# A routed-expert block and a dilated-attention block on one core: raw rows turned before their norms, and a twelfth weight slot

**Profiler page.** The page is one execution under the profiler, slowest core; times in us unless marked ns, Lnnn a source line. Parts: engine busy times, 40 slices in busy tenths (PEclk is TensorE's granted clock), DMA queues, the critical chain, the costliest instruction groups (busy, mean ns, idle before and its releaser), DMA issues.

```text
span 1337.8 us, 12093 instructions
## 1 busy us (share of the span) xinstructions
PE 1117.2 (84%) x5319; PEld 696.7 (52%) x5319; DVE 253.9 (19%) x585; ACT 179.3 (13%) x354; POOL 18.3 (1%) x47
## 2 busy tenths in 40 slices
PE   6989999898965666465575679999999889999997
PEld 2778988765422212121231234444688648888643
DVE  4233243423110000000000041101353310000000
ACT  2213325101100000000000031111333010000000
POOL 1000000000000000000000010000000000000000
PEclk9989999997977867787787889999999989999999
DMA  8732334484799999999999995336223334453200
GB/s 299 243 126 91 110 108 163 185 319 184 309 428 427 429 425 427 430 426 428 428 429 427 394 348 182 126 126 219 90 101 126 126 108 146 139 178 137 95 16 16
DMA packets 89631, 318.31 MB, mean 238 GB/s; under 512 B 8684, under 2 KB 34392, under 8 KB 78824
## 3 DMA queue, kind: packets, MB, share of 16 engines
q1 hardware_dynamic: 81536, 313.53, 59.9%
q10 hardware_dynamic: 8040, 3.96, 1.1%
HBM read 316.43 MB, written 1.05 MB: 237 GB/s over the span
## 4 chain that ended last, share of the span: by engine, by line
PE 69%; DMA 23%; DVE 3%; ACT 2%; SPq 1%; issue 1%; ACTq 0%; POOL 0%; POOLq 0%; DVEq 0%
PE bank L537 13%; PE bank L961 12%; PE bank L528 11%; PE bank L651 10%; PE bank L708 5%; DMA ring<-in_w_gate 5%; DMA ring<-in_w_up 5%; DMA ring<-in_w_down 4%; PE bank L859 4%; DMA arena<-in_w_gate 4%; DMA arena<-in_w_down 3%; DMA arena<-in_w_up 2%; PE bank L941 2%; PE bank L636 2%; PE bank L746 2%; SPq L310 1%
## 5 line engine op out<-in xcount | busy, mean ns | idle before, releaser
L708 PE MATMUL bank<-ring,arena 128*32 128x512 f32 x512 | 128.0, 733 | 61.3 <-DMA ring<-in_w_up 27.7
L537 PE MATMUL bank<-ring,arena 128*128 128x512 f32 (+1 forms) x400 | 175.4, 598 | 1.6 <-DVE arena L1278 1.6
L708 PE MATMUL bank<-arena 128*32 128x512 f32 x384 | 128.0, 738 | 55.7 <-DMA ring<-in_w_gate 21.2
L528 PE MATMUL bank<-arena,ring 128*128 128x256 f32 (+1 forms) x704 | 157.8, 386 | 1.2 <-DVE arena L1360 1.2
L961 PE MATMUL bank<-arena,ring 128*128 128x256 f32 x704 | 154.7, 383 | 0.8 <-DVE arena L1278 0.8
L528 PEld LDWEIGHTS bank<-arena,ring 128*128 128x128 f32 x704 | 134.6, 192 | 23.0 <-DVE arena L1360 1.5
L961 PEld LDWEIGHTS bank<-arena,ring 128*128 128x128 f32 x704 | 135.5, 193 | 20.0 <-DVE arena L1278 1.2
L651 PE MATMUL bank<-ring,arena 128*128 128x512 f32 x304 | 131.2, 593 | 6.5 <-DVE arena L1470 5.4
L537 PEld LDWEIGHTS bank<-ring,arena 128*128 128x128 f32 (+1 forms) x400 | 73.9, 187 | 97.1 <-issue 94.6
L651 PEld LDWEIGHTS bank<-ring,arena 128*128 128x128 f32 x304 | 57.5, 190 | 78.8 <-issue 78.8
L708 PEld LDWEIGHTS bank<-ring,arena 128*32 128x32 f32 x512 | 31.8, 132 | 113.3 <-issue 113.3
(11 more groups left out here) (273 smaller groups left out, 871.2 us busy)
## 6 DMA issues: line engine op xcount, KB each, us to landing
ring<-in_w_in SPq DMA_DIRECT2D x27, 2048.0 KB, 9.2
ring<-in_w_up SPq DMA_DIRECT2D x20, 2048.0 KB, 35.0
ring<-in_w_gate SPq DMA_DIRECT2D x16, 2048.0 KB, 34.8
arena<-in_w_gate SPq DMA_DIRECT2D x16, 2048.0 KB, 33.9
ring<-in_w_down SPq DMA_DIRECT2D x14, 2048.0 KB, 32.6
arena<-in_w_down SPq DMA_DIRECT2D x14, 2048.0 KB, 35.5
arena<-in_w_up SPq DMA_DIRECT2D x12, 2048.0 KB, 32.8
ring<-in_w_ffn_gate SPq DMA_DIRECT2D x11, 1024.0 KB, 5.3
```

Of the source, the lines that this page charges most:

```text
L528: last = mm(b[:, 0:n], w3(s, KC)[:, k, m * P:(m + 1) * P], hn[:, k, lo:lo + n], start=(k == 0), stop=(k == KC - 1))
L537: last = mm(b[0:n, :], hn[:, k, lo:lo + n], w3(s, KC)[:, k, :], start=(k == 0), stop=(k == KC - 1))
L708: last = mm(bank[b][e * CAP:(e + 1) * CAP, :], xgT[:, k, e * CAP:(e + 1) * CAP], w[e][:, k, :], start=(k == 0), stop=(k == KC - 1))
```

**Timings so far.**

| | before |
|---|---|
| median of three runs | 1340.3 us (1337.79 to 1340.61) |
| profiled execution, its own time | 1339.59 us |
| span of the profile | 1337.8 us |
| PE busy | 1117.2 us (84%) |
| DVE busy | 253.9 us (19%) |
| ACT busy | 179.3 us (13%) |
| HBM read | 316.43 MB |
| chain that ended last | PE 69%, DMA 23%, DVE 3%, ACT 2% |

**Computes.**

```python
# first block: hn = rmsnorm(h, norm1_g), h = 16 meta rows and 256 rows of x
proj = hn @ w_in                                   # 1024 x 6144
o_a = hgrn2_branch(q_pre, f_pre, i_pre, og_pre, lb, hg_norm_g)
o_b = rglru_branch(lx, ly, conv_w, conv_b, w_r, b_r, w_i, b_i, lam)
merged = sigmoid(ga) * (o_a @ w_up_a) + sigmoid(gb) * (o_b @ w_up_b)
h = h + merged @ w_out
# experts: hf = rmsnorm(h, norm2_g)
g_sel = argmax(hf @ w_group + b_group)             # one of 4 groups
top_vals, top_idx = top_k(exp_logits[g_sel], 2)    # 2 of its 8 experts
y = (silu(xb @ w_gate[e]) * (xb @ w_up[e])) @ w_down[e]   # 1024 -> 512 -> 1024
x = rmsnorm(h + out, final_g)[:, 16:]
# second block
h = rmsnorm_2(x, norm1_g_2)
proj = h @ w_in_2                                  # q, k, v of 3 groups, uv, two gates
merged = gate_a * (attn @ w_proj_attn) + gate_b * (sgu @ w_proj_sgu)
x = x + merged @ w_out_2
h2 = rmsnorm_2(x, norm2_g_2)
x = x + (silu(h2 @ w_ffn_gate) * (h2 @ w_ffn_up)) @ w_ffn_down
return rmsnorm_2(x, final_g_2)
```

**Patch.**

- Start: x is loaded by SyncE's queue ahead of the weights, whose first unit comes in two halves; the weights no longer wait until the parameters have been issued. TensorE transposes raw x; VectorE scales the columns by norm1_g alone. The first unit is projected from these raw columns, and the row factor is applied when the result is taken from the bank. The factors are spread over all partitions by a product with ones, to make the normed columns for the other units. The 16 meta rows are projected in four column strips of 32.
- The step that forms the recurrent states is cut in pieces and placed between the columns of the fourth and fifth units; half of unit gb0 comes ahead of the LRU gates; both merges and the out projections are ordered so that they start on finished parts.
- Router: the raw sum h is turned and scaled by norm2_g, the first tile within the out projection, with half of its logits there; the row factor is applied to the logits. ScalarE, not TensorE, puts h into the banks that collect the experts' rows. Fewer VectorE steps choose.
- Slots: a twelfth slot (`extra`), which no earlier unit uses, is the first of the experts' order; the second block begins with slot 0.
- Second block: the raw sum is turned, its first half before the last expert unit, and scaled by final_g times norm1_g_2; the product of both row factors is applied as q, k and v of the first group are taken from the banks, and multiplied into the columns for the later units.

```diff
-NSLOT = 11
-MOE_SLOTS = [0, 1, 6, 7, 8, 2, 3, 9, 4, 5, 10]
-B2_SLOTS = [4, 5, 0, 1, 2, 3]
+NSLOT = 12
+MOE_SLOTS = [11, 0, 1, 6, 7, 8, 2, 3, 9, 4, 5, 10]
+B2_SLOTS = [0, 1, 2, 3, 4, 5]
...
-            sp.wait_ge(S("params_issued"), 1)
+            for t in range(NT):
+                sp.dma_start(h[:, t, :], A["x"][0, t * P:(t + 1) * P, :]).then_inc(S(f"x_in{t + 1}"), 16)
...
+            for t in range(NT):
+                pe.wait_ge(S(f"x_in{t + 1}"), 16)
+                for half in range(2):
+                    for c in range(4):
+                        k = 4 * half + c
+                        last = tr(bank[2 * t + half][:, c * P:(c + 1) * P], h[:, t, k * P:(k + 1) * P], ident[:, :])
+                    last.then_inc(S("x_turned"), 1)
...
+            def project_meta(s):
+
+                b = out_bank()
+                for k in range(0, KC, 4):
+                    for c in range(4):
+                        last = mm(b[32 * c:32 * c + 32, :], hnT[:, k + c, 0:32], w3(s, KC)[:, k + c, :],
+                                  start=(k == 0), stop=(k == 4))
...
+            s3 = take1(3)
+            project_cols(s3, hnT, 0, TT, (0, 1))
+            turn_k(0)
+            project_cols(s3, hnT, 0, TT, (2, 3))
+            turn_k(1)
+            s4 = take1(4)
+            project_cols(s4, hnT, 0, TT, (0,))
+            kv(0)
+            kv(1)
+            project_cols(s4, hnT, 0, TT, (1, 2, 3))
...
+            out_projection(take1, 16, mT, "merged", 0, KC, lambda: turn_raw(0), lambda: logits(0, range(0, 4)))
+            logits(0, range(4, 6))
+            turn_raw(1)
+            logits(0, range(6, 8))
+            logits(1, range(KC))
...
-                link(v.tensor_tensor(scratch, vals, vmax.to_broadcast([P, 2, n]), ALU.is_lt))
-                link(v.scalar_tensor_tensor(out=scratch, in0=scratch, scalar=1000.0, in1=io, op0=ALU.mult, op1=ALU.add))
+                for t in range(NT):
+                    last = v.scalar_tensor_tensor(out=scratch[:, t, :], in0=vals[:, t, :], scalar=vmax[:, t, :],
+                                                  in1=order64[:, 0:n], op0=ALU.is_lt, op1=ALU.add)
...
-            turn_rows(((0, P), (1, P)), "n3", [xn2[:, 0, :], xn2[:, 1, :]], 2)
-            pe.wait_ge(S("norm_done"), 2 * ROWS["n3"] + 4)
+            s0 = take2(0)
+            b0, b1 = out_bank(), out_bank()
+            pe.wait_ge(S("raw_done"), 2)
+            steps(s0, b0, 0, (0, 1))
+            turn_half(1)
+            steps(s0, b0, 0, (2, 3))
+            steps(s0, b1, 1, (0, 1, 2, 3))
+            pe.wait_ge(S("raw_done"), 3)
+            steps(s0, b0, 0, (4, 5, 6, 7)).then_inc(S("projected"), 1)
...
             for n in range(11):
-                if n == 7:
+                if n == 2:
                     pe.wait_ge(S("classed"), 1)
...
+                if n == 0:
+                    dve.wait_ge(S("s_spread"), 1)
+                    link(v.tensor_copy(sbc, bank[7][:, 0:T]))
+                    for k in range(KC):
+                        last = v.tensor_tensor(hn2c[:, k, :].rearrange("p (c j a) -> p c j a", c=4, j=4),
+                                               hn2[:, k, :].rearrange("p (a j c) -> p c j a", j=4, c=4),
+                                               sbc.rearrange("p (a j c) -> p c j a", j=4, c=4), ALU.mult)
+                    last.then_inc(S("classed"), 1)
```

More of the change, by code:

```diff
@@ L290, in build @@
         pdt = cst[:, 40:48]
+        gains3 = cst[:, 56:64]
+        g2c = cst[:, 48:56]
         def w3(s, k):
@@ L521, in out_bank, with project_cols @@
                 return bank[n % 4]
-            def project_cols(s, hn, lo, n):
-                for m in range(4):
+            def project_cols(s, hn, lo, n, ms=range(4)):
+                for m in ms:
                     b = out_bank()
@@ L539, in project_rows, with turn_meta @@
                     last.then_inc(S("projected"), 1)
-            pe.wait_ge(S("norm_done"), 2 * ROWS["n1"] + 6)
-            project_rows(take1(0), ((0, META), (META, P), (META + P, P)), hnT)
+            def turn_meta():
+                pe.wait_ge(S("norm_rows"), 1)
+                for half in range(2):
+                    for c in range(4):
+                        k = 4 * half + c
+                        last = tr(bank[4 + half][:, c * META:(c + 1) * META], xn[2][0:META, k * P:(k + 1) * P],
+                                  ident[0:META, 0:META])
+                    last.then_inc(S("norm_turned"), 1)
@@ new lines, in spread_rstd @@
+            def spread_rstd(t):
+                pe.wait_ge(S("r_diag"), t + 1)
+                mm(bank[(7, 3)[t]][:, 0:P], ones[:, :], r_diag[:, t, :], start=True, stop=True) \
+                    .then_inc(S("r_spread"), 1)
+            def project_meta(s):
+                b = out_bank()
+                for k in range(0, KC, 4):
+                    for c in range(4):
+                        last = mm(b[32 * c:32 * c + 32, :], hnT[:, k + c, 0:32], w3(s, KC)[:, k + c, :],
+                                  start=(k == 0), stop=(k == 4))
+                last.then_inc(S("projected"), 1)
@@ new lines, in _ @@
+            pe.wait_ge(S("half_landed"), 16)
+            for t in range(NT):
+                b = out_bank()
+                pe.wait_ge(S("x_scaled"), 2 * (t + 1))
+                for k in range(KC):
+                    if t == 0 and k == 4:
+                        take1(0)
+                    last = mm(b[:, :], rT[:, k, t * P:(t + 1) * P], w3(0, KC)[:, k, :], start=(k == 0), stop=(k == KC - 1))
+                last.then_inc(S("projected"), 1)
+                if t == 0:
+                    turn_meta()
+                else:
+                    spread_rstd(0)
+                    spread_rstd(1)
@@ L627, in _ @@
                 for k in range(HEADS):
[L628 to L631, removed]
+                    last = mm(columns(4, m), w3(13 % RING, 4)[:, k, m * P:(m + 1) * P],
+                              oT[:, k, :], start=(k == 0 and m < 4), stop=(k == HEADS - 1), skip_group_check=True)
+            last.then_inc(S("projected_a"), 1)
+            pe.wait_ge(S("evac"), n_out[0])
             pe.wait_ge(S("ob_ready"), 1)
@@ L641, in out_projection @@
-            def out_projection(take, u0, src, ready, total):
+                last.then_inc(S("projected_b"), 1)
+            def out_projection(take, u0, src, ready, before, total, between=None, later=None):
                 slots = []
-                for t in range(NT):
-                    for k in range(total):
[L646 to L654, removed]
@@ L668, in _ @@
[L668 to L671, removed]
+                for k in range(total):
+                    if k % 4 == 0:
+                        slots.append(take(u0 + k // 4))
+                    pe.wait_ge(S(ready), before + max(k + 1, min(6, total)))
+                    for half in range(2):
+                        last = mm(bank[half][:, :], src[:, k, 0:P], w3(slots[k // 4], 4)[:, k % 4, half * 512:(half + 1) * 512],
+                                  start=(k == 0), stop=(k == total - 1))
@@ new lines, in out_projection @@
+                last.then_inc(S("out_projected"), 1)
+                for half in range(2):
+                    for k in range(total):
+                        if later is not None and half == 1 and k == total // 2:
+                            later()
+                        last = mm(bank[2 + half][:, :], src[:, k, P:T],
+                                  w3(slots[k // 4], 4)[:, k % 4, half * 512:(half + 1) * 512],
+                                  start=(k == 0), stop=(k == total - 1))
+                    last.then_inc(S("out_projected"), 1)
+                    if between is not None and half == 0:
+                        between()
@@ new lines, in turn_raw, with logits @@
+            def turn_raw(t):
+                pe.wait_ge(S("rows_added"), t + 1)
+                for half in range(2):
+                    for c in range(4):
+                        last = tr(bank[2 * t + half][:, c * P:(c + 1) * P],
+                                  h[:, t, :].rearrange("p (q k) -> p k q", k=KC)[:, 4 * half + c, :], ident[:, :])
+                    last.then_inc(S("norm_turned"), 1)
+            def logits(t, steps):
+                for k in steps:
+                    if k == 0:
+                        pe.wait_ge(S("norm_done"), 2 * ROWS["n2"] + 2 * t + 2)
+                        pe.wait_ge(S("rw_loaded"), 16 * 5)
+                    last = mm(bank[t][:, 0:36], hfT[:, k, t * P:(t + 1) * P], rw[:, k, :],
+                              start=(k == 0), stop=(k == KC - 1))
+                if k == KC - 1:
+                    last.then_inc(S("logits"), 1)
@@ L799, in _, with turn_half @@
             pe.wait_ge(S("y_first"), 1)
-            combine((0,))
+            combine((0,)).then_inc(S("combined"), 1)
+            def turn_half(half, done="raw_turned"):
+                for t in range(NT):
+                    pe.wait_ge(S("y_added"), 1 if half == 0 else 2 + t)
```

(99 more changed lines are left out.)

413 lines of the change are left out of this document (242 added, 171 removed).

**Effect.** Faster: a run takes 2.9% less time than it did.

| | after |
|---|---|
| median of four runs | 1300.74 us (1299.1 to 1301.67) |
| ratio to the kernel before | 0.9708, 95% interval 0.9691 to 0.9725 |
| span of the profile | 1297.1 us (before 1337.8) |
| PE busy | 1101.8 us (85%) |
| DVE busy | 261.6 us (20%) |

The kernel is 39.5 us faster, and 1300.7 us lies 2.7 us above the forecast. The bytes are the same and TensorE is busy for only 15 us less; most of what was gained is waiting.

The account below looks back on a forecast made before the run. TensorE was taken to bound the first and second blocks, expert weight transfers the stage between. Gains of 31 us up to the last expert unit, plus 11, minus 3, plus 3, made 42 us: 1,298 us, range 1,285 to 1,315.

Parts of the forecast that it names:

- Behind the experts: From the last combine to the second block's first projection: of 12.8 us only eight transposes (1.9 us) stay, worth 11 us.
- the expert stage is a rigid row of transfers: Expert stage: 96 weight transfers of 2,048 KB bound it, so 26 us saved ahead start the stream earlier.
- a slot is one transfer: Expert weight stream: the twelfth slot shortens it by one transfer, 4.9 us.
- First block: Ahead of the router, TensorE-bound: start 8.5 us, state step 5 us and filled waits 7 us.
- The start: Kernel start: raw rows transposed early, meta rows in four strips; first projection ends near 32 us, not 40.7, worth 8.5 us.
- the state step: First block: the 9.0 us step, about half of it waiting, is spread into projections, worth 5 us.
- The waits around the gates of the second recurrent branch and the merge: First block: waits of together about 8 us are filled by other projections, worth 7 us.
- Router: Out projection's end to first expert product: 5.5 us moves into the out projection, choosing loses some seven links; 5.5 us net.
- The class copies: Second block: the third unit waits about 3 us for VectorE's eight strided products, a loss of 3 us.
- The rest: The second merge and the split adds give 3 us.
- The way to slower that was named: First block: denser TensorE work granted a 0.80 clock costs 60 us more, near 1,358 us; slower had chance 0.03.

**Why the prediction was right, and which of its terms were not.**

The kernel went from 1340.2 to 1300.7 us; 1,298 us was forecast, in a range of 1,285 to 1,315 us. **The main cause: TensorE reaches the experts 33.6 us earlier (the first expert product starts at 308.0 us and not at 341.6), the stream of expert weights takes 4.8 us less, and the stream moves as one block, so that both are found again where it ends.** Behind the experts the change gave little: 40.7 us are gained in the span, and 38.4 us of them stood when the last expert unit but one had landed.

**That the expert stage is a rigid row of transfers: right.** From the first expert product to the landing of the last unit but one it took 422.04 us before, 417.27 us after. Over five variants with twelve slots it was 416.6 to 417.1 us, wherever it began between 308.6 and 313.5 us; with eleven slots put back it was 422.14 us. With two of the fillings of the first block taken back, the first expert product came 5.5 us later, the last landing but one 5.2 us later and the end of the span 4.9 us later. So in the stream a slot is one transfer, 4.9 us as forecast, and time gained ahead of the stream is not lost in it. In the whole kernel the slot is not clear of noise: with eleven slots the span was 2.6 us longer and the median 1.9 us.

**First block, forecast 20.5 us, measured 25.4.** The start gave 8.4 us (8.5 forecast) and the state step 5.7 (5). The start is not all kept, however: TensorE then waits 1.65 us for ScalarE, which is still issuing small loads, and this wait lies in the stretch of the state step. In all seven executions of the changed kernel and its edits TensorE went on behind this wait at 49.3 to 49.7 us, whether the first unit had ended at 29.9 or at 32.3 us. The waits around the gates of the second recurrent branch and the merge were put at 7 us out of "about 8" (in the trace they come to 9.2: 1.4, 0.8, 4.3 and 2.7 us) and gave 11.4, because matmuls behind a wait had been slow as well. The 64 matmuls of the first up projection took 15.66 us behind a wait of 4.3 us, and take 13.81 us now that there is none.

**Router, forecast 5.5 us, measured 8.2**, from the start of the out projection to the first expert product. The forecast carried the 7.06 us of logits over as they were. They had run with the granted clock at 0.50, the lower of the two levels, 1.2 GHz, behind waits for the norm, the longest of 4.6 us; now they stand in and behind the out projection, and the clock is at 1.00 there (282 to 295 us). Part of this is given back: the products with the identity, which had filled the time of choosing, are gone from TensorE; it stands idle for 4.6 us, the clock is at 0.50 behind it, and the gathering takes 6.15 us and not 3.85. With those products put back the gathering took 3.84 us, but the products took 6.13 us in the way of the products behind them, and the way from the out projection to the first expert product became only 1.0 us shorter.

**Behind the experts, forecast 11 us, measured 3.0: the step that failed.** The sum counted the chain of two norms, transposes and scalings that the change takes away, and took for granted that nothing else stood in that time. TensorE's test for a crowded expert did: a register load and a branch over code that these inputs never enter. Before, it lay under the chain of norms; now TensorE stands still for 5.42 us behind the last combine, the products that collect the experts' results, and the next matmuls run at a granted clock of 0.50 (four take 3.75 us and not 1.98). Without load, branch and code the same stretch was 8.2 us shorter, so 11.2 us better than before the change, which is the 11 us of the forecast, and the kernel took 1291.5 us. With the register load alone moved ahead of the experts the pause was still 4.52 us (one execution): most of it belongs to the branch. A packet of instructions arrives within the pause, and none of that queue does without the branch. It comes 2.5 us behind the last combine, in the kernel before too, and 1.6 us behind it with the early load, and TensorE goes on 2.9 us later either way. That the wait is for it is the likely reading; no run separated the fetch from the branch itself. The Trainium skill, "Runtime: NRT & Kernel Launch", section "Instruction fetch mechanics", says that a taken branch to a page that isn't at hand forces a DMA fetch before the engine can go on; the packet agrees with it. In this stretch the weights of the second block hold the DMA engines at a share of 1.05.

**The class copies, forecast -3 us, measured -6.1.** The wait was foreseen, at 3 us, and was 3.8 us (the eight products took 4.11 us); the clock behind it was not: it was 0.59 in the first 4 us, and the 32 matmuls of the third unit took 15.59 us and not 13.73. The wait is wider than its need: the third unit's transposes only need the bank that the spread factors stood in, and the copies are first read five units later. With a signal of its own for the bank, the stretch from the end of the second unit to the end of the third was 5.6 us shorter and the kernel took 1293.8 us.

**The rest, forecast 3 us, measured 5.4**, of which 2.7 us lie between the third unit and the second out projection, where the second merge is.

So the parts ahead of the experts were right in their mechanism, but that the total was so near was luck: terms that were too small (5 us in the first block, 3 in the router, 2 in the rest) stood against terms that were too good (8 and 3 us behind the experts). The way to slower that was named, a granted clock of 0.80 in the denser first block, did not come: the clock was 1.00 from 50 to 295 us, and the first 32 matmuls of 512 columns of the out projection take 13.73 us, as sets of the same size do in the second block. The 0.80 of the expert stage was no sign of it: TensorE worked there for only 254 of 410 us, and the matmuls behind a wait for weights were the slow ones (a granted clock of 0.50 from 726.6 to 731 us, behind a wait of 10.6 us).

**What to carry to other kernels.**

Where a stage is a fixed row of transfers, cut the trace at its first use and its last landing: what is gained ahead of it was kept here almost whole (a delay of 5.5 us at its first use was 5.2 us at its last landing but one), and what lies behind it is a sum of its own. When a chain of waits is taken away, list everything that the engine did under it, control flow included, for it can become the path; and let a wait stand for the one thing that it protects, here a bank, not for the end of a longer job. Price a wait with the matmuls behind it: here 1.8 to 3.0 us on 32 to 64 of them, beside the wait itself.

**What the runs showed of the hardware.**

- The branch over code that is not entered cost TensorE 4.5 us at a time when the DMA engines were full, and the register load ahead of it 0.9 us (one execution). Whether it costs less when the DMA engines are free was not tried.
- ScalarE stood from 34.28 to 47.37 us over the issue of five small loads of router weights, while the weights of the first block filled the DMA engines. TensorE waited 1.65 us for ScalarE behind it; in the run without the crowded-expert test, whose code is the same up to there, 4.46 us, and its out projection began at 263.0 us and not at 260.8. ScalarE was free again at 47.1 to 47.6 us in all seven executions, whether it began these loads at 32.0 or at 34.3 us. Where TensorE had ended the first unit early and waited 4.1 to 4.9 us, the next 96 matmuls took 23.1 to 23.6 us, and 21.39 us behind waits of 1.65 and 2.20 us: so ending the first unit sooner gained nothing there and made these matmuls slower, by about as much as the start of the out projection differs between these executions (260.6 to 263.0 us). Other places for the loads were not tried.
- At the end of the router the granted clock fell whether TensorE was then idle or not: with the identity products in place TensorE was busy for all of 295 to 300 us, at 0.59. Ahead of it stood, in both kernels, small products of 36 columns and waits of 0.4 and 0.6 us; which of them lowers the clock was not separated.
